# Three 32-byte pads ahead of the constants' followers and the dense mixer's tiles

## The edit

Three unused tiles of 8 float32 values in each partition (32 bytes) are allocated: one behind `cst`, one behind `par`, and one in the dense scope behind `spad`. No instruction is added, removed or reordered.

`cst` has 1160 values (4640 bytes), `par` 242 (968 bytes), `hpad` 858 (3432 bytes) and `spad` 774 (3096 bytes); all other tiles up to `stat` have a multiple of 64 bytes. If each tile begins at the next multiple of 32 bytes, `rows`, `par`, `stat`, `z` and the `f_*` tiles begin 32 bytes past a multiple of 64 before the change and at a multiple of 64 after it. All other tiles begin at a multiple of 64 both before and after it.

```diff
         cst = sb("cst", [P, C_ALL])
+        sb("to_64_bytes_cst", [P, 8])
         rows = sb("rows", [P, 3, P])
         par = sb("par", [P, NROW + 2 * NCW])
+        sb("to_64_bytes_par", [P, 8])
         pool_bd = sb("pool_bd", [P, 2 * NPOOL, P])
...
         spad = sb("spad", [P, NSC, SCTAPS - 1 + S], scope=dense)
+        sb("to_next_64_bytes", [P, 8], scope=dense)
         stat = sb("stat", [P, 8, S], scope=dense)
```

## The program it belongs to

```python
for l in range(DEPTH):
    x = x + mixer_block(rms_norm(x, mix_norm_g[l]), w_in[l], ..., w_out[l])
    x = x + memory_cross_attention(rms_norm(x, xattn_norm_g[l]), mem_k, mem_v, w_q[l], w_o[l])
    h = rms_norm(x, ffn_norm_g[l])
    if l % 2 == 0:
        x = x + swiglu(h, w_gu_dense[l // 2], w_down_dense[l // 2])      # D_FF = 2816
    else:
        x = x + moe_swiglu(h, w_router[l // 2], w_gu_moe[l // 2], w_down_moe[l // 2])
return rms_norm(x, final_norm_g)                # 8 experts, D_FF_EXPERT = 3584, top 2

def causal_depthwise_conv(x, w): ...            # 3 taps and 31 taps in the mixer
def swiglu(h, w_gu, w_down):
    g, u = jnp.split(h @ w_gu, 2, axis=-1)
    return (jax.nn.silu(g) * u) @ w_down
```

## The kernel as it stood

| | us |
|---|---|
| median of three runs | 1623.79 (1620.0 to 1624.55) |
| the profiled execution's own time | 1622.62 |
| its span | 1620.8 |
| TensorE matmuls, busy | 1532.5 (95%) |
| VectorE, busy | 1258.4 (78%) |
| ScalarE, busy | 1008.1 (62%) |
| GpSimd, busy | 66.8 (4%) |
| VectorE's `w_lo` splits (L355), busy | 960.7 |
| the convolution taps (L984), busy | 66.6 |

### Its profile

The page is one execution under the profiler, slowest core; times in us unless marked ns, Lnnn a source line. Parts: engine busy times, 40 slices in busy tenths (PEclk is TensorE's granted clock), DMA queues, the critical chain, the costliest instruction groups (busy, mean ns, idle before and its releaser), DMA issues.

```text
span 1620.8 us, 21289 instructions
## 1 busy us (share of the span) xinstructions
PE 1532.5 (95%) x8017; PEld 1317.8 (81%) x8017; DVE 1258.4 (78%) x1012; ACT 1008.1 (62%) x862; POOL 66.8 (4%) x88
## 2 busy tenths in 40 slices
PE   6897989999899797999999999999999999999993
PEld 6896879999798686888888888888888888888883
DVE  5987564444659645888988888888888888888886
ACT  5344444333454444777777777777777777777774
POOL 3200003000020001000000000000000000000000
PEclk9998999999999897999999999999999999999997
DMA  9643439955443334899999999999999999999993
GB/s 348 219 158 121 139 127 326 337 182 183 156 156 105 117 105 169 333 375 359 397 388 355 396 387 353 395 378 365 394 376 366 394 372 374 395 369 375 395 371 140
DMA packets 211361, 476.06 MB, mean 294 GB/s; under 512 B 8082, under 2 KB 32835, under 8 KB 211313
## 3 DMA queue, kind: packets, MB, share of 16 engines
q1 hardware_dynamic: 203568, 448.82, 76.5%
q0 software_dynamic: 6304, 21.26, 3.9%
q10 hardware_dynamic: 1440, 5.31, 0.8%
HBM read 454.92 MB, written 20.45 MB: 293 GB/s over the span
## 4 chain that ended last, share of the span: by engine, by line
issue 60%; PE 32%; DVE 5%; ACT 1%; DMA 1%; POOL 0%; POOLq 0%; SPq 0%; DVEq 0%; ACTq 0%
PE bank L1360 6%; PE bank L1361 6%; PE bank L1362 6%; DVE z L984 1%; PE bank L1372 1%; PE bank L1374 1%; PE bank L1373 1%; DVE w_lo L355 1%; PE bank L1341 1%; PE bank L1583 1%; PE bank L1582 1%; PE bank L1584 1%; PE bank L1455 1%; PE bank L1519 1%; PE bank L1535 1%
## 5 line engine op out<-in xcount | busy, mean ns | idle before, releaser
L355 DVE TENSOR_TENSOR w_lo<-raw,w_hi 128x2048 fp32r<-128x2048 f32 (+1 forms) x422 | 960.7, 2287 | 265.9 <-ACT w_hi L350 265.9
L350 ACT ACTIVATE w_hi<-raw 128x2048 fp32r<-128x2048 f32 (+1 forms) x422 | 807.0, 1914 | 285.4 <-PE bank L1655 105.4
L1653 PE MATMUL bank<-w_hi,xe_hi 128*128 128x512 f32 x896 | 355.0, 396 | 1.2 <-DVE w_lo L355 1.0
L1655 PE MATMUL bank<-w_hi,xe_lo 128*128 128x512 f32 x896 | 350.2, 391 | 0.0
L1654 PE MATMUL bank<-w_lo,xe_hi 128*128 128x512 f32 x896 | 349.7, 390 | 0.0
L1360 PE MATMUL bank<-act_hi,w_hi 128*128 128x256 f32 x816 | 235.6, 289 | 8.2 <-issue 4.2
L1361 PE MATMUL bank<-act_lo,w_hi 128*128 128x256 f32 x816 | 233.8, 287 | 0.0
L1362 PE MATMUL bank<-act_hi,w_lo 128*128 128x256 f32 x816 | 233.7, 286 | 0.0
L1653 PEld LDWEIGHTS bank<-w_hi,xe_hi 128*128 128x128 f32 x896 | 168.9, 188 | 37.7 <-DVE w_lo L355 4.1
L1655 PEld LDWEIGHTS bank<-w_hi,xe_lo 128*128 128x128 f32 x896 | 168.5, 188 | 36.0
L1654 PEld LDWEIGHTS bank<-w_lo,xe_hi 128*128 128x128 f32 x896 | 168.9, 188 | 33.7
(11 more groups left out here) (248 smaller groups left out, 1249.2 us busy)
## 6 DMA issues: line engine op xcount, KB each, us to landing
raw<-in_w_gu_moe_dram SPq DMA_DIRECT2D x227, 1024.0 KB, 7.4
raw<-in_w_down_moe_dram SPq DMA_DIRECT2D x112, 1024.0 KB, 7.4
raw<-in_w_gu_dense_dram SPq DMA_DIRECT2D x22, 1024.0 KB, 5.1
raw<-in_w_in_dram SPq DMA_DIRECT2D x16, 1024.0 KB, 8.6
raw<-in_w_down_dense_dram SPq DMA_DIRECT2D x11, 1024.0 KB, 4.9
x_sorted<-stat POOLq DMA_DIRECT2D x17, 512.0 KB, 12.5
raw<-in_w_mem_kv_dram SPq DMA_DIRECT2D x8, 1024.0 KB, 6.7
raw<-in_w_out_dram SPq DMA_DIRECT2D x8, 1024.0 KB, 4.8
```

The source lines that it names most:

```text
L350: nc.scalar.activation(w_hi[q % SPLIT][:, 0:n], raw[q % RAW][:, 0:n], ACT.Copy).then_inc(hi_done, 1)
L355: nc.vector.tensor_tensor(w_lo[q % SPLIT][:, 0:n], raw[q % RAW][:, 0:n], w_hi[q % SPLIT][:, 0:n].bitcast(F32), ALU.subtract).then_inc(lo_d ...
L1653: mm(dst, xe_hi[:, kk, :], hi[:, k, :], start=kk == 0, stop=False)
L1655: ins = mm(dst, xe_lo[:, kk, :], hi[:, k, :], start=False, stop=kk == KD - 1)
```

## Expected

The prediction took TensorE to set the end of the run nearly everywhere. It subtracted 1.3 us for the `f_hi` matmuls and nothing for other engines: 1623.8 - 1.3 = 1622.5 us, with a range from 1618 to 1628.

## Timing with the edit

Slower: a run takes 1.4% more time than it did.

The changed kernel takes 1646.08 us (1643.16 to 1647.24, five runs), the kernel before 1623.04 us (1620.0 to 1624.55, five runs). The ratio is 1.0139 (95% interval 1.0126 to 1.0152): slower by 23 us. The profiled execution took 1647.15 us, with a span of 1645.4 us and a mean granted clock of 0.973, where it was 0.972 before.

The account below looks back on a forecast made before the run.

Parts of the forecast that it names:

- TensorE sets the end nearly everywhere: Mid dense feed-forward part: TensorE busy for all of 120 us at full clock, VectorE for 58 us of them.
- The expert stage uses none of the tiles whose alignment changes: Longest stage: no tile with changed alignment used, except that earlier zero stores read `stat`; no gain or loss counted.
- VectorE's price of a misaligned tile is about 1%: VectorE products: 691 ns reading `f_sil`, 683 ns on aligned tiles; an engine with time to spare, so no gain expected.
- the prediction's way to a faster kernel: Mixer's long chain of taps: a misalignment price the durations don't show, 6 us or more; chance of over 0.3% faster 0.12.
- Matmuls that load `f_hi` gain up to 10 ns, about 1.3 us in all: Dense feed-forward: 399 ns against 389 with `act_hi`; 3 x 88 matmuls gaining 10 ns make 2.6 us, half expected.
- The way to a slower kernel: Feed-forward start: zero stores read aligned `stat` faster, crowd weight loads, some 6 us, so 1630 us; over 0.3% slower 0.07.

## Looking back

### Why the prediction was wrong: the expert stage's tiles had moved too

The change puts 64 bytes ahead of the expert tiles, and the 4032 expert matmuls of 512 columns became some 6 ns slower each (from 389 or 390 ns to 395 or 396 ns, in the rows that stream `w_lo`). In the two traces this stage lost 21.6 of the 24.5 us. The matmuls slowed because the tile that is loaded into TensorE (`xe_hi`, `xe_lo`, `a_hi`, `a_lo`, the activations) and the tile that is streamed through it (`w_hi`, `w_lo`, the split weights) no longer start at the same place modulo 256 bytes, here called in step. With the change kept and the expert tiles put back to that relation by larger pads, the kernel took 1623.52 us against 1622.41 us before.

Point by point:

- **TensorE sets the end nearly everywhere.** Right. It is why 6 ns a matmul appear in full in the kernel's time.
- **The expert stage uses none of the tiles whose alignment changes.** This step failed. The prediction held that the change can only make an access to the tiles with a new alignment cheaper or dearer. It judged by multiples of 64 bytes alone, by which the expert tiles are unchanged, and so the longest stage stood in the sum at nothing. The expert tiles had moved by 64 bytes against `w_hi` and `w_lo`, which stand ahead of the pads, and the stage lost 21.6 us. The table sorts the 512-column matmuls of eight traces: the two kernels, and six in which further unused pads moved tiles. The distance is the start of the loaded tile less that of the streamed one, modulo 256. `act_hi` holds the activations of the projections, `f_hi` those of the dense feed-forward part. The projection behind the mixer, which also loads `act_hi`, is left out: in part of its instances the granted clock was lower, so its `w_lo` row has a mean of 420 ns before and 424 ns after, with a median of 389 ns in both.

| distance, bytes | pairing | mean ns of a 512-column matmul (`w_lo` row) |
|---|---|---|
| 0 | expert tiles before; all from `w_hi` on moved together; in step modulo 512 | 389 to 390 |
| 0 | `act_hi` before and after | 389 |
| 0 | `f_hi` after | 390 |
| 0 (256 apart modulo 512) | `a_hi` in the changed kernel with larger pads | 389 |
| 64 | expert tiles after; with only `w_hi`, `w_lo` moved; `xe_hi` moved alone | 395 to 396 |
| 64 | `act_hi` with only `w_hi`, `w_lo` moved, and in the change with them moved | 395, 396 |
| 64 | `f_hi` in the change with `w_hi`, `w_lo` moved | 394 |
| 128 | expert tiles in the change moved on by 64 bytes more; in the change with `w_hi`, `w_lo` moved; `a_hi` moved alone | 394 to 395 |
| 160 | `f_hi` before, with all from `w_hi` on moved together, and with `xe_hi` moved alone | 399 |
| 224 | `f_hi` with only `w_hi`, `w_lo` moved | 395 |

- **VectorE's price of a misaligned tile is about 1%.** It was nothing that the rows show: the 512-wide product that reads `f_sil` took 691 ns before and 692 ns after, the short convolution's three-operand form 478 and 480 ns. So the 1% between two products on different tiles was no price of alignment. The mixer's long chain of taps, the prediction's way to a faster kernel, didn't gain either: its 138 taps took 66.6 us before and 66.7 us after.
- **Matmuls that load `f_hi` gain up to 10 ns, about 1.3 us in all.** The size came out, and by luck, since half of the full 2.6 us was taken without a reason. The three groups had 394, 399 and 392 ns and now have 390, 390 and 389, together (34.7 + 35.1 + 34.5) - (34.4 + 34.4 + 34.2) = 1.3 us of busy time. The full 10 ns were never a price of each matmul: they are the one group of 399 ns, and over the three groups the mean was 395 ns. The cause is another too: the pads happened to put `f_hi` at distance 0 from `w_hi`. With all tiles from `w_hi` on moved by 64 bytes, the alignment of `f_hi` modulo 128 changed and the 399 ns stayed. The total does not show the gain: the expert stage started 2.9 us later after the change.
- **The way to a slower kernel was the zero stores that read `stat`.** They had no part: with `stat` where the change puts it the kernel takes 1646.08 us or, with the expert tiles back in step, 1623.52 us.

The rows of the kernel before could compare `f_hi` with `act_hi`, but they could not say which of the two things that differ between them, the place or the distance, makes the difference.

The Trainium skill, "TensorE: Matmul & The Clock Gate", section "Step-by-step: what each phase is for", says that TensorE has two independent SBUF read ports, so that loading the next weights does not steal read bandwidth from the running matmul. No run here shows the ports. What the runs show is that the rate of load and matmul pairs still depends on where the two tiles start: 3633 matmuls in 800 us in step and 3552 out of step, 2% fewer. The same page of the Trainium skill, under "Phases on the wall clock", gives about 216 ns as the gap of 512-column matmuls at the full clock. This kernel's are further apart: 229.6 ns in the mean in step and 235.0 ns out of step, at a granted clock of 1.00.

What stays open is the mechanism below this. The runs show a relation of the starts of two tiles. A period of 256 bytes fits every row, with one step of 256 tried (`a_hi` and `a_lo`), and a period of 128 is ruled out, since a distance of 128 is slow. They do not show what in the memory or the engine has that period. A rival keeps a part: ScalarE writes `w_hi` and VectorE writes `w_lo` while TensorE works, so the distance could be that of a loaded tile and a written one. The traces speak against either writer alone: among the matmuls from 700 to 1500 us with nothing on ScalarE during them or in the 200 ns before, the mean record rose from 389.2 ns (191 of them) to 395.2 ns (375), and among those with nothing on VectorE from 390.3 ns (62) to 397.2 ns (77). None had neither beside it, and no run took the writers away.

Of the 2.9 us that the dense part lost, no cause was tested. About 1.5 us of them lie near 500 us, where the granted clock was 0.86 in the changed kernel and 1.00 before. In the three further traces with the three pads in place it was 0.86, 0.86 and 0.95 there, and 1.00 in the three without them; what brings it about is open.

### What to carry to other kernels

Before a tile is added or resized in a kernel that TensorE binds, list the starting addresses of all tiles behind it, and compare the loaded with the streamed tiles of the costliest matmuls modulo 256 bytes. Here in-step starts were worth 1.4% of the kernel (1646.08 us without them, 1623.52 us with them), while 64-byte alignment by itself was worth nothing. That holds for the 512-column matmuls; those of 256 columns leaned the other way, as the next section shows. When an engine is 100% busy before and after, compare the count of its instructions in an equal stretch.

### What the runs showed of the hardware

- The loss out of step is steady and hardly depends on the distance. Over the three products that load `f_hi` or `f_lo`, the mean of a 512-column fp32r matmul was 390 ns at a distance of 0, 394 ns at 64, and 395 ns at 160 and at 224. The pattern within the three follows the distance: 394, 399 and 392 ns came back to the nanosecond after both tiles had moved by 64 bytes.
- It is the other way round for the dense part's 256-column matmuls, which load the weights `w_hi` and `w_lo` and stream `act_hi` and `act_lo`. In the stretch from 310 to 420 us of the kernel before, in step:

```profile
L1360 PEld LDWEIGHTS bank<-act_hi,w_hi 128*128 128x128 f32 x214 | 41.0, 192 | 0.3
...
L1360 PE MATMUL bank<-act_hi,w_hi 128*128 128x256 f32 x213 | 60.2, 283 | 0.0
```

and in the kernel with only the split weights moved by 64 bytes, 64 bytes out of step:

```profile
L1362 PEld LDWEIGHTS bank<-act_hi,w_hi 128*128 128x128 f32 x217 | 40.7, 188 | 0.3
...
L1362 PE MATMUL bank<-act_hi,w_hi 128*128 128x256 f32 x217 | 60.8, 280 | 0.0
```

The load has 188 ns instead of 192 and the matmul 280 instead of 283. In the changed kernel, where these tiles are in step as before, the rows have 192 and 283 ns. Three ns on 2448 such matmuls would be an estimated 7 us. No total shows that gain by itself, since the dense part's 512-column matmuls with `act_hi` became some 6 ns slower at once. With only the split weights moved, the expert stage began at 641.9 us instead of 642.4 us; with them moved in the changed kernel it began at 639.8 us instead of 645.0 us. A kernel with `act_hi` out of step and the expert tiles in step was not tried.
